# Moving the scratch half of SBUF to the same place within 512 bytes as the activations and split weights

## The chip, the cores and the metric

The kernel runs on one core of one Trainium2 chip. The metric is device time in microseconds (us) of one launch. The engines are TensorE (PE, with its weight loads shown apart as PEld), VectorE (DVE), ScalarE (ACT), GpSimd (POOL) and SyncE (SP), whose queue issues all DMA transfers. SBUF is addressed per partition; a tile's address below is its byte offset in each of the 128 partitions.

## What is computed

Three layers on a sequence of 512 frames with 1024 channels, each a mixer and a feed-forward part with a short causal convolution (`FFN_HIDDEN` = 2816), all in fp32:

```python
x = x + rms_norm(mix(gdn(h @ w_in), ssd(h @ w_in)) @ w_out)      # first layer: delta rule and SSD heads
f = causal_dwconv(rms_norm(x) @ w_up)                            # [512, 5632]
x = x + rms_norm((silu(gate) * up) @ w_down)
x = x + even_mixer(rms_norm(x))        # stick-breaking attention and pooling, then @ w_out_even
x = x + conv_ffn(rms_norm(x))          # @ ffn_w_up, conv, silu(a) * g, @ ffn_w_down
x = x + odd_mixer(rms_norm(x))         # gated linear attention, then @ w_out_odd
x = x + conv_ffn(rms_norm(x))
```

## The kernel before

Activations lie channel-major: a tile is 128 channels by `S` = 512 frames, 2048 bytes a partition (`TILE`). Every large product runs in three passes of single-pass fp32 (`F32R`): the weight is split into a rounded part and its rest, and so is the activation, and `multiply` issues for each block of 128 channels three matmuls of 128 x 128 weights with 512 columns: high weight with high activation (line 253), high weight with low activation (254), low weight with high activation (255). A *unit* is one output tile of 128 channels over `kt` blocks: `kt` = 8 (24 matmuls), or 11 in the down projection (33 matmuls, two units to an output tile). In the first layer's output projection lines 2632 to 2634 do the same.

For each unit SP loads the weights into one of four `raw` buffers, ScalarE writes the rounded copy to `whi` (line 185), VectorE the rest to `wlo` (line 191), two buffers each, ahead of TensorE. `fan` (lines 229 to 231) starts a stage with two or three units side by side; two of them have their split weights in `first_hi`, `first_lo`, so that they can be made while the stage before still uses `whi` and `wlo`. The order of instructions on each engine is written out by hand, with semaphores.

Addresses are given by hand too. `fixed` packs the lasting tiles from the bottom: the stream `X`, the normed input `HH` and `HL` (high and low part), `raw`, `whi`, `wlo`, parameters `par`, constants `cst`, `small`. What is left above is a scratch region that starts at `FREE` and is laid out anew in each stage in steps of `TILE`, and six temporaries that start at `TMP` at its end. In the scratch region lie the high and low parts of the other matmul inputs: `FH`, `FL` (down projections, 48 units), `MH`, `ML` and `PH`, `PL` (output projections of the second and third layer, 8 units each), `DH`, `DL` (half of the first layer's, 8 units), the weights `first_hi`, `first_lo` and `early_hi`, `early_lo`, and all of the heads' tiles. The temporaries are `taps`, or `sq`, `hn`, `ln`, `rs`, in the same place.

In the first layer eight small tables lie above the 48 scratch tiles, at `tab0`; per-head scalars are read from them by VectorE and ScalarE.

The two tiles that the change is about, `multiply`'s moving operand and its weights, are these:

```python
wh, wl = whi[w][:, k * P:(k + 1) * P], wlo[w][:, k * P:(k + 1) * P]
nc.tensor.matmul(a[:, :], wh, tile(hi, k), start=start and k == 0, stop=False)
```

A weight block is 512 bytes a partition and an activation tile 2048, so that each block of a tile begins at the same place within 512 bytes as the tile itself.

Of the kernel before, what the change touches and what calls it, by code (L numbers as in the profile page):

```python
# [25 lines left out]
P = 128  # L26
S = 512
D = 1024
KD = D // P
# [1 line left out]
KF = F // P  # L31
HALF = KF // 2
TILE = 4 * S
LINE = 128
RAW = 4
SPLIT = 2
EPS = 1e-6
# [27 lines left out]
def program(nc, x_in, w8, w11, par_in, cst_in, small_in, out, plan):  # L65
    cols = columns()
    ctx = ExitStack()
    with ctx:

        top = [(nc.sbuf_base + 31) // 32 * 32]  # L70

        def fixed(name, shape, dt=F32):
            t = nc.alloc_sbuf_tensor_at(name, shape, dt, offset=top[0])
            top[0] += (4 * shape[1] + 31) // 32 * 32
            return t

        X = fixed("X", [P, KD * S])
        base_h = top[0]
        HH = fixed("HH", [P, KD * S], F32R)
        HL = fixed("HL", [P, KD * S], F32R)  # L80
        Y = nc.alloc_sbuf_tensor_at("Y", [P, KD * S], F32, offset=base_h)
        raw = [fixed(f"raw{j}", [P, HALF * P]) for j in range(RAW)]
        whi = [fixed(f"whi{j}", [P, HALF * P], F32R) for j in range(SPLIT)]
        wlo = [fixed(f"wlo{j}", [P, HALF * P], F32R) for j in range(SPLIT)]
        par = fixed("par", [P, cols.n])
        cst = fixed("cst", [P, 15 * P])
        small = fixed("small", [P, small_in.shape[1]])
        FREE = (top[0] + LINE - 1) // LINE * LINE
        TMP = (nc.sbuf_usable_end - 6 * TILE) // LINE * LINE

        def place(name, n, offset, dt=F32):
            assert offset >= FREE and offset + 4 * n <= nc.sbuf_usable_end, name
            return nc.alloc_sbuf_tensor_at(name, [P, n], dt, offset=offset)
# [19 lines left out]

        sq = [place(f"sq{j}", S, TMP + j * TILE) for j in range(2)]
        hn = [place(f"hn{j}", S, TMP + (2 + j) * TILE) for j in range(2)]
        ln = place("ln", S, TMP + 4 * TILE)
        rs = place("rs", S, TMP + 5 * TILE)
        squares = place("squares", KD * S, FREE + 24 * TILE)
        taps = [place(f"taps{j}", S, TMP + j * TILE) for j in range(4)]
        FH = place("FH", KF * S, FREE, F32R)  # L120
        FL = place("FL", KF * S, FREE + KF * TILE, F32R)
        assert FREE + 2 * KF * TILE <= TMP
        first_weights = {}
        for at0 in (0, 8, 16):
            first_weights[at0] = [tuple(place(f"first_{n}{at0}_{j}", KD * P, FREE + (at0 + 4 * j + 2 * m) * TILE, F32R)
                                        for m, n in enumerate(("hi", "lo"))) for j in range(2)]
# [1215 lines left out]
        def scratch1(name, n, dt=F32):  # L1342
            t = place(name, n * S, off[0], dt)
            off[0] += n * TILE
            assert off[0] <= FREE + 32 * TILE
            return t
# [4 lines left out]
        Y1 = place("Y1", 8 * S, FREE + 24 * TILE)  # L1351
        sq1 = [place(f"sq1_{j}", S, FREE + (20 + j) * TILE) for j in range(2)]
        tab0 = FREE + 48 * TILE
        t_soft, t_ld, t_exp, t_nbe, t_beta, t_neg, t_sum, t_negsum = (place(n, k, tab0 + 4 * o) for n, k, o in (
            ("t_soft", 128, 0), ("t_ld", 96, 128), ("t_exp", 288, 224), ("t_nbe", 32, 512), ("t_beta", 32, 544),
            ("t_neg", 24, 576), ("t_sum", 32, 600), ("t_negsum", 32, 632)))
        conv_out = scratch1("conv_out", 4)
        l_tab, l_arg, l_soft = (place("l_" + n, S, FREE + k * TILE) for k, n in enumerate(("tab", "arg", "soft")))

# [143 lines left out]
        class Conv:  # L1503
# [14 lines left out]
        l_xt = [at_tile(f"l_xt{j}", k) for j, k in enumerate((45, 41, 43))]  # L1518
        l_x, l_m, l_yt, l_small, l_t, l_vb, l_kd = (at_tile("l_" + n, k) for n, k in (
            ("x", 46), ("m", 47), ("yt", 5), ("small", 6), ("t", 7), ("vb", 3), ("kd", 4)))  # L1520
        l_ors = place("l_ors", S, tab0 + (664 * 4 + LINE - 1) // LINE * LINE)
        l_r, l_state = l_small[:, 0:P], l_small[:, 3 * P:4 * P]
        l_vn = [l_small[:, P:2 * P], l_small[:, 2 * P:3 * P]]

# [1152 lines left out]
        n = dict(next_first=None, u=-1, t=0, sq=0, rms=0, hn=0, h=0, ffn=0, pair=0, scaled=0, ssum=0, add=0, hh=0, tap=0, conv=0, x=0, w8=0, w11=0)  # L2677
# [299 lines left out]
```

## Time and profile before

| | us |
|---|---|
| median of 3 runs (2159.14 to 2168.34) | 2159.37 |
| profiled execution, span from first to last instruction | 2157.8 |
| TensorE busy in it | 2109.7 |
| VectorE busy | 1213.1 |
| ScalarE busy | 906.3 |
| GpSimd busy | 325.6 |

The profiled execution's own time is its span; the median lies 1.6 us above it, about what a launch adds outside the first and last instruction. In a row of the trace a matmul's duration runs into the next one's (the array is pipelined), so how fast matmuls follow one another is read from their starts, or from how many start in a stretch. `L254 PE MATMUL acc<-FL,whi` is line 254 on TensorE, writing `acc` from moving operand `FL` and weights `whi`; buffer numbers are left out.

### The profile page before, as it was taken

To read this page: it belongs to the slowest core of one execution; us is meant where nothing else is said; L and a number is where in the kernel's file an instruction comes from. 1 tells how busy PE (TensorE), PEld (TensorE's weight loads), DVE (VectorE), ACT (ScalarE), POOL (GpSimd) and SP (SyncE) were. 2 spreads that over 40 slices of the span, in tenths; PEclk is the share of its full clock that TensorE was granted. 3 is DMA by queue.
4 is the path that set the end of the run, shared out by engine and by line. 5 is a ranking of instruction groups with operands and counts; after the bars stand their busy time and mean duration, and the time that the engine had idled before them with its cause. 6 is when DMAs were issued, how large, how long until landed. Compare 5 with 4: busy or idle time off the path is not lost.

```text
span 2157.8 us, 26841 instructions
## 1 busy us (share of the span) xinstructions
PE 2109.7 (98%) x9776; PEld 1698.0 (79%) x9776; DVE 1213.1 (56%) x1663; ACT 906.3 (42%) x1282; POOL 325.6 (15%) x266
## 2 busy tenths in 40 slices
PE   6999999999999999999999999999999999999999
PEld 5778888878868888877766888888878878888887
DVE  5898755765366665226544566653354465666522
ACT  6883445434254444224564444442242354444311
POOL 0002121220122222001302122210000011222100
PEclk9999999999999999999999999999999999999999
DMA  7323322122323233221111333232222122323321
GB/s 234 93 77 92 86 74 69 59 69 69 101 65 97 94 94 120 94 86 59 59 40 50 97 94 94 95 116 96 80 77 88 51 78 88 98 97 97 114 94 66
DMA packets 81481, 188.96 MB, mean 88 GB/s; under 512 B 19824, under 2 KB 40432, under 8 KB 81392
## 3 DMA queue, kind: packets, MB, share of 16 engines
q1 hardware_dynamic: 81392, 187.75, 27.6%
q8 instruction: 59, 0.97, 0.2%
q14 instruction: 30, 0.25, 0.0%
HBM read 178.28 MB, written 9.44 MB: 87 GB/s over the span
## 4 chain that ended last, share of the span: by engine, by line
PE 92%; DVE 4%; ACT 2%; issue 1%; DMA 0%; POOL 0%; SPq 0%; ACTq 0%; DVEq 0%; POOLq 0%
PE acc L253 23%; PE acc L255 23%; PE acc L254 23%; PE bank L1726 1%; PE bank L1245 1%; PE bank L229 1%; PE bank L230 1%; PE bank L231 1%; PE acc L2634 1%; PE acc L2633 1%; PE acc L2632 1%; PE bank L2017 1%; PE bank L253 1%; PE bank L255 1%; PE bank L254 1%
## 5 line engine op out<-in xcount | busy, mean ns | idle before, releaser
L253 PE MATMUL acc<-HH,whi 128*128 128x512 f32 x1600 | 642.1, 401 | 7.1 <-DVE wlo L191 4.5
L255 PE MATMUL acc<-HH,wlo 128*128 128x512 f32 x1600 | 624.4, 390 | 0.0
L254 PE MATMUL acc<-HL,whi 128*128 128x512 f32 x1600 | 623.5, 390 | 0.0
L185 ACT ACTIVATE whi<-raw 128x1024 fp32r<-128x1024 f32 (+1 forms) x293 | 324.2, 1108 | 573.5 <-PE acc L255 543.4
L191 DVE TENSOR_TENSOR wlo<-raw,whi 128x1024 fp32r<-128x1024 f32 (+1 forms) x293 | 400.9, 1369 | 287.8 <-ACT whi L185 287.8
L253 PEld LDWEIGHTS acc<-HH,whi 128*128 128x128 f32 x1600 | 301.1, 188 | 74.1 <-DVE wlo L191 11.0
L255 PEld LDWEIGHTS acc<-HH,wlo 128*128 128x128 f32 x1600 | 300.5, 188 | 64.0
L254 PEld LDWEIGHTS acc<-HL,whi 128*128 128x128 f32 x1600 | 301.1, 188 | 62.0 <-issue 4.1
L253 PE MATMUL acc<-FH,whi 128*128 128x512 f32 x528 | 208.9, 396 | 0.0
L255 PE MATMUL acc<-FH,wlo 128*128 128x512 f32 x528 | 208.6, 395 | 0.0
L254 PE MATMUL acc<-FL,whi 128*128 128x512 f32 x528 | 208.5, 395 | 0.0
L388 DVE TENSOR_TENSOR acc<-acc,rs 128x512 f32<-128x512 f32 x150 | 104.8, 699 | 174.8 <-PE acc L255 174.8
L480 POOL TENSOR_TENSOR taps<-taps,taps 128x512 f32<-128x512 f32 x66 | 85.5, 1295 | 507.1 <-DVE taps L466 451.3
L445 ACT ACTIVATE FH<-taps 128x512 f32 (+1 forms) x66 | 41.8, 633 | 199.1 <-POOL taps L480 199.1
L253 PEld LDWEIGHTS acc<-FH,whi 128*128 128x128 f32 x528 | 99.1, 188 | 24.2 <-issue 0.2
L254 PEld LDWEIGHTS acc<-FL,whi 128*128 128x128 f32 x528 | 99.1, 188 | 24.2 <-issue 0.2
L255 PEld LDWEIGHTS acc<-FH,wlo 128*128 128x128 f32 x528 | 99.1, 188 | 24.1
L343 POOL TENSOR_TENSOR hn<-hn,sq 128x512 f32<-128x512 f32 x24 | 36.8, 1532 | 418.6 <-ACT sq L336 418.6
L466 DVE SCALAR_TENSOR_TENSOR taps<-acc,par,taps 128x510 f32<-128x510 f32 x117 | 87.6, 749 | 14.7 <-DVE taps L462 0.5
L485 POOL TENSOR_TENSOR FL<-taps,FH 128x512 f32 (+1 forms) x66 | 85.6, 1297 | 59.9 <-ACT FH L445 59.9
L436 ACT ACTIVATE taps<-acc,par 128x512 f32<-128x512 f32 x117 | 89.1, 762 | 1.6 <-DVE acc L388 1.6
L462 DVE SCALAR_TENSOR_TENSOR taps<-acc,par,taps 128x511 f32<-128x511 f32 x117 | 86.7, 741 | 0.0
(394 smaller groups left out, 2673.1 us busy)
## 6 DMA issues: line engine op xcount, KB each, us to landing
raw<-w SPq DMA_DIRECT2D x257, 512.0 KB, 3.5
raw<-w SPq DMA_DIRECT2D x48, 704.0 KB, 4.0
X<-x SPq DMA_DIRECT2D x4, 512.0 KB, 5.2
x_dram<-small SPq DMA_DIRECT2D x8, 256.0 KB, 4.4
xt_dram<-small SPq DMA_DIRECT2D x8, 256.0 KB, 3.6
a_dram<-l_am SPq DMA_DIRECT2D x8, 256.0 KB, 3.7
l_xt<-xt_dram SPq DMA_DIRECT2D x8, 256.0 KB, 3.5
l_x<-x_dram SPq DMA_DIRECT2D x8, 256.0 KB, 3.3
```

Of the source, the lines that this page charges most:

```text
L185: nc.scalar.activation(hi[:, 0:kt * P], raw[u % RAW][:, 0:kt * P], ACT.Copy).then_inc(w_hi_ready, 1)
L191: nc.vector.tensor_tensor(lo[:, 0:kt * P], raw[u % RAW][:, 0:kt * P], hi[:, 0:kt * P].bitcast(F32), ALU.subtract).then_inc(w_lo_ready, 1)
L253: nc.tensor.matmul(a[:, :], wh, tile(hi, k), start=start and k == 0, stop=False)
L254: nc.tensor.matmul(a[:, :], wh, tile(lo, k), start=False, stop=False)
L255: last = nc.tensor.matmul(a[:, :], wl, tile(hi, k), start=False, stop=stop and k == kt - 1)
L388: nc.vector.tensor_tensor(a[:, :], a[:, :], rs[:, :], ALU.mult).then_inc(scaled, 1)
L436: nc.scalar.activation(taps[j][:, :], a[:, :], ACT.Identity, scale=w(2), bias=w(3)).then_inc(tap_ready, 1)
L445: nc.scalar.activation(o, taps[j - 1][:, :], ACT.Copy).then_inc(fh_ready, 1)
L462: nc.vector.scalar_tensor_tensor(out=taps[j][:, 1:S], in0=a[:, 0:S - 1], scalar=w(1), in1=taps[j][:, 1:S], op0=ALU.mult, op1=ALU.add).then ...
L466: nc.vector.scalar_tensor_tensor(out=taps[j][:, 2:S], in0=a[:, 0:S - 2], scalar=w(0), in1=taps[j][:, 2:S], op0=ALU.mult, op1=ALU.add).then ...
L480: nc.gpsimd.tensor_tensor(taps[2 * b][:, :], taps[2 * b][:, :], taps[2 * b + 1][:, :], ALU.mult).then_inc(prod_ready, 1)
L485: nc.gpsimd.tensor_tensor(o, taps[2 * b][:, :], h.bitcast(F32), ALU.subtract).then_inc(f_ready, 1)
```

## The change

`LINE` goes from 128 to 512, and `FREE` and `TMP` are no longer rounded to a multiple of it, but to a place that is a whole number of `LINE` away from `HH` (`base_h`). An assertion says that the split weights already are. To make room for the 384 bytes that `FREE` moves up, five of the eight tables of the first layer move into columns 1024 to 1175 of `raw[0]`, which the 1024-column weights of that layer leave unused, and `l_ors` takes their place. The addresses, as the two programs have them:

| | before | from `HH`, modulo 512 | after | from `HH`, modulo 512 |
|---|---|---|---|---|
| `HH`, `HL` | 32896, 49280 | 0 | same | 0 |
| `raw`, `whi`, `wlo` (first of each) | 65664, 88192, 99456 | 0 | same | 0 |
| `cst`, `small` | 114400, 122080 | 96 | same | 96 |
| `FREE`: `FH`, `MH`, `first_hi`, `l_blk`, ... | 126208 | 128 | 126592 | 0 |
| `FREE` + n `TILE`: `FL`, `PH`, `DH`, `l_am`, ... | | 128 | | 0 |
| `TMP`: `taps`, `sq`, `hn` | 216960 | 256 | 216704 | 0 |
| `t_soft`, `t_ld` | 224512, 225024 | 128 | 224896, 225408 | 0 |
| `t_nbe`, `t_beta`, `t_neg`, `t_sum`, `t_negsum` | 226560 to 227167 | | in `raw[0]` | |

`HH` itself lies 128 past a multiple of 512. The sequence of instructions on every engine, with its shapes and waits, is the same in both programs; only addresses differ.

```diff
--- before.py
+++ after.py
@@ -31,7 +31,7 @@
 KF = F // P
 HALF = KF // 2
 TILE = 4 * S
-LINE = 128
+LINE = 512
 RAW = 4
 SPLIT = 2
 EPS = 1e-6
@@ -80,13 +80,16 @@
         HL = fixed("HL", [P, KD * S], F32R)
         Y = nc.alloc_sbuf_tensor_at("Y", [P, KD * S], F32, offset=base_h)
         raw = [fixed(f"raw{j}", [P, HALF * P]) for j in range(RAW)]
+        base_w = top[0]
         whi = [fixed(f"whi{j}", [P, HALF * P], F32R) for j in range(SPLIT)]
         wlo = [fixed(f"wlo{j}", [P, HALF * P], F32R) for j in range(SPLIT)]
         par = fixed("par", [P, cols.n])
         cst = fixed("cst", [P, 15 * P])
         small = fixed("small", [P, small_in.shape[1]])
-        FREE = (top[0] + LINE - 1) // LINE * LINE
-        TMP = (nc.sbuf_usable_end - 6 * TILE) // LINE * LINE
+        assert (base_h - base_w) % LINE == 0
+        FREE = top[0] + (base_h - top[0]) % LINE
+        TMP = nc.sbuf_usable_end - 6 * TILE
+        TMP -= (TMP - base_h) % LINE
 
         def place(name, n, offset, dt=F32):
             assert offset >= FREE and offset + 4 * n <= nc.sbuf_usable_end, name
@@ -1351,9 +1354,10 @@
         Y1 = place("Y1", 8 * S, FREE + 24 * TILE)
         sq1 = [place(f"sq1_{j}", S, FREE + (20 + j) * TILE) for j in range(2)]
         tab0 = FREE + 48 * TILE
-        t_soft, t_ld, t_exp, t_nbe, t_beta, t_neg, t_sum, t_negsum = (place(n, k, tab0 + 4 * o) for n, k, o in (
-            ("t_soft", 128, 0), ("t_ld", 96, 128), ("t_exp", 288, 224), ("t_nbe", 32, 512), ("t_beta", 32, 544),
-            ("t_neg", 24, 576), ("t_sum", 32, 600), ("t_negsum", 32, 632)))
+        t_soft, t_ld, t_exp = (place(n, k, tab0 + 4 * o) for n, k, o in (
+            ("t_soft", 128, 0), ("t_ld", 96, 128), ("t_exp", 288, 224)))
+        t_nbe, t_beta, t_neg, t_sum, t_negsum = (raw[0][:, KD * P + o:KD * P + o + k] for k, o in (
+            (32, 0), (32, 32), (24, 64), (32, 88), (32, 120)))
         conv_out = scratch1("conv_out", 4)
         l_tab, l_arg, l_soft = (place("l_" + n, S, FREE + k * TILE) for k, n in enumerate(("tab", "arg", "soft")))
 
@@ -1518,7 +1522,7 @@
         l_xt = [at_tile(f"l_xt{j}", k) for j, k in enumerate((45, 41, 43))]
         l_x, l_m, l_yt, l_small, l_t, l_vb, l_kd = (at_tile("l_" + n, k) for n, k in (
             ("x", 46), ("m", 47), ("yt", 5), ("small", 6), ("t", 7), ("vb", 3), ("kd", 4)))
-        l_ors = place("l_ors", S, tab0 + (664 * 4 + LINE - 1) // LINE * LINE)
+        l_ors = place("l_ors", S, tab0 + 512 * 4)
         l_r, l_state = l_small[:, 0:P], l_small[:, 3 * P:4 * P]
         l_vn = [l_small[:, P:2 * P], l_small[:, 2 * P:3 * P]]
```

## Rows read from the trace of the kernel before

**Rows 1.** The page: busy time, share and count of each engine.

```profile
PE 2109.7 (98%) x9776; PEld 1698.0 (79%) x9776; DVE 1213.1 (56%) x1663; ACT 906.3 (42%) x1282; POOL 325.6 (15%) x266
```

**Rows 2.** The page: chain that ended last, shares by engine.

```profile
PE 92%; DVE 4%; ACT 2%; issue 1%; DMA 0%; POOL 0%; SPq 0%; ACTq 0%; DVEq 0%; POOLq 0%
```

**Rows 3.** Waits of TensorE: waiting line, releaser, total us, times, longest.

```profile
PE bank L1726 <- issue: 6.1, 3, 3.5
...
PE acc L253 <- DVE PL L764: 2.7, 1, 2.7
```

**Rows 4.** Groups by line and form, TensorE: count | busy us, mean ns | idle.

```profile
L254 PE MATMUL acc<-HL,whi 128*128 128x512 f32 x1600 | 623.5, 390 | 0.0
...
L254 PE MATMUL acc<-FL,whi 128*128 128x512 f32 x528 | 208.5, 395 | 0.0
...
L230 PE MATMUL bank<-HL,first_hi 128*128 128x512 f32 x80 | 31.5, 394 | 0.0
...
L254 PE MATMUL acc<-PL,whi 128*128 128x512 f32 x64 | 25.9, 404 | 0.0
...
L2633 PE MATMUL acc<-DL,whi 128*128 128x512 f32 x48 | 18.9, 394 | 0.0
...
L2633 PE MATMUL acc<-HL,whi 128*128 128x512 f32 x48 | 18.7, 389 | 0.0
```

**Rows 5.** Timeline of TensorE, 526 to 565 us: start us, us, line, tiles.

```profile
526.14 0.39 PE L2632 MATMUL acc<-HH,whi 128*128 128x512 f32 x1
...
547.90 0.40 PE L2632 MATMUL acc<-DH,whi 128*128 128x512 f32 x1
...
553.49 0.39 PE L2632 MATMUL acc<-HH,whi 128*128 128x512 f32 x1
...
558.95 0.40 PE L2632 MATMUL acc<-DH,whi 128*128 128x512 f32 x1
...
564.54 0.39 PE L2632 MATMUL acc<-HH,whi 128*128 128x512 f32 x1
```

**Rows 6.** Timeline of TensorE, third FFN: first, last rows of its stretches.

```profile
1802.26 0.80 PE L253 MATMUL bank<-HH,whi 128*128 128x512 f32 x1
...
2031.31 0.40 PE L253 MATMUL acc<-FH,whi 128*128 128x512 f32 x1
...
2154.27 0.40 PE L255 MATMUL acc<-FH,wlo 128*128 128x512 f32 x1
```

**Rows 7.** Windows, third up and down stage: us; PE, PEld, DVE, ACT, POOL busy; PEclk.

```profile
1820.00:2020.00 200.00, 200.00 (x884) 165.48 (x883) 129.00 (x148) 83.52 (x111) 48.75 (x38) 1.00 0.31 99
2035.00:2150.00 115.00, 115.00 (x494) 92.51 (x493) 28.61 (x23) 21.28 (x16) 2.58 (x2) 1.00 0.26 85
```

**Rows 8.** Groups by line and form, VectorE, two SBUF sources.

```profile
L309 DVE TENSOR_TENSOR HL<-normed_x,HH 128x512 fp32r<-128x512 f32 x8 | 5.5, 690 | 0.1
...
L2423 DVE TENSOR_TENSOR DL<-O,DH 128x512 fp32r<-128x512 f32 x8 | 5.1, 684 | 0.0
```

**Rows 9.** Groups by line and form, TensorE with the constants.

```profile
L376 PE MATMUL bank<-squares,cst 128*128 128x512 f32 x16 | 7.5, 591 | 0.0
...
L1214 PE MATMUL acc<-sq,cst 128*128 128x512 f32 x12 | 6.1, 594 | 0.0
```

**Rows 10.** One window over the span, instructions that read `cst` alone: PE busy (count).

```profile
0.00:2158.00 2158.00, 149.19 (x648) 90.01 (x648) 6.82 (x10) 40.19 (x34) 1.00 0.28 88
```

**Rows 11.** DMA issues: tiles, queue, count, KB each, median us to landing.

```profile
raw<-w SPq DMA_DIRECT2D x257, 512.0 KB, 3.5
...
a_dram<-l_am SPq DMA_DIRECT2D x8, 256.0 KB, 3.7
l_xt<-xt_dram SPq DMA_DIRECT2D x8, 256.0 KB, 3.5
...
l_blk<-a_dram SPq DMA_DIRECT2D x8, 64.0 KB, 2.3
xt_dram<-l_blk SPq DMA_DIRECT2D x8, 64.0 KB, 2.9
```

## The prediction

> **What bounds the kernel now.** I read the page's busy times and its chain first. TensorE is busy for 2109.7 of 2157.8 us [rows 1], and 92% of the chain that ended last is TensorE, 4% VectorE [rows 2]. So time goes away mainly where one matmul follows the one before sooner, and nearly all of what is saved there reaches the end. TensorE's own waits are few; the two of [rows 3] are what is not paced by its own rate inside the heads and at the third layer's output projection.
>
> The change removes no instruction and moves none in its order; it changes where operands lie. So the question is whether the rate of the matmuls depends on the place. I asked for the groups by form and compared groups with the same shape, clock and stage that differ only in the operands' places [rows 4]. Where moving operand and weights begin at the same place within 512 bytes (`HL` with `whi`), a matmul shows 390 and 389 ns. Where they lie 128 bytes apart it shows 395 (`FL`), 394 (`first_hi` as weights under `HL`), 394 (`DL`); `PL` shows 404, but that mean holds some matmuls after a wait. It makes no difference which of the two is the one that lies off. These durations run into one another, so I took the rate from starts. The output projection of the first layer is the cleanest place: it has the same line, the same weight buffers and units of 24 matmuls that alternate between `DH` and `HH` [rows 5]. `DH` units take 553.49 - 547.90 = 5.59 and 564.54 - 558.95 = 5.59 us, the `HH` unit between takes 558.95 - 553.49 = 5.46. That is 0.13 / 24 = 5.4 ns a matmul. The 96 matmuls on `HH` ahead of it take 547.90 - 526.14 = 21.76 us, 226.7 ns each, against 232.9 in the `DH` units: 6.2 ns.
>
> The down projections hold two thirds of such matmuls. In the third one, 42 `HH` units (1008 matmuls) run from 1802.26 to 2031.31, 227.2 ns each, and then 528 matmuls on `FH`, `FL` from 2031.31 to the last start at 2154.27, 122.96 / 527 = 233.3 ns each [rows 6]. The surplus is 6.1 ns. The clock is 1.00 in both stretches, the 2.4 GHz level, and TensorE does not idle in either [rows 7], so it is neither clock nor waiting.
>
> **The change part by part.** (1) `FREE` goes from 128 to 0 within 512 of `HH`. The matmuls whose operands then come to the same place are 1584 on `FH` and `FL` (3 x 528), 192 on `PH` and `PL` (3 x 64), as many on `MH` and `ML` and on `DH` and `DL`, which are 8 units of 24 each too, and 240 with `first_hi` or `first_lo` (3 x 80); the counts are those of [rows 4], with three lines to each. The 48 on `early_hi` at the start run right behind a wait and I give them nothing. The surplus is bounded by 5.4 and 6.2 ns from [rows 5]. For the 1584 I take 6.0, near to their own 6.1: 9.5 us. For the other 816 I take 5.5, since the one clean place among them gives 5.4 to 6.2: 4.5 us. The sum is 14.0 us. Some of it meets a wait: the first matmuls on `PH` run into the 2.7 us wait for `PL` [rows 3], and so do the first units on `MH` and `DH` and the first blocks of the five fans, which follow the activation as it is made. I take 160 matmuls at 6 ns as lost there, 1.0 us. What is left is 13.0 us.
>
> The cover for the faster down stage is the work of the other engines: in 115 us of it ScalarE is busy for 21.28 and VectorE for 28.61 us [rows 7], for one and the same number of units, so a stage that is 3% shorter waits for neither.
>
> (2) `TMP` goes from 256 to 0. Its tiles are read by matmuls only together with `cst`, which lies at 96. The pair `squares` with `cst`, 32 apart, takes 591 ns, the pair `sq` with `cst`, 160 apart, 594 [rows 9]. After the change both are 96 apart, a distance that no row shows. 648 matmuls read `cst` [rows 10]; at 3 ns each way that is 2 us in either direction, and I take nothing.
>
> (3) VectorE, ScalarE and GpSimd read and write the moved tiles. VectorE's subtraction with its sources 128 apart (`normed_x`, `HH`) takes 690 ns and with both at the same place (`O`, `DH`) 684 [rows 8]. I see no dependence beyond 6 ns and cost this at nothing. If these 6 ns were real they would lie beside matmuls.
>
> (4) The five tables in `raw[0]` are read by as many instructions of the same shape as before. Nothing is loaded there while they live, since that layer's loads end at column 1024. I cost them at nothing.
>
> (5) DMA transfers that end in the scratch region start 128 bytes past a multiple of 256 now, and at a multiple of 256 before. In each head of the first layer four of them follow one another (`l_am` out, `l_blk` in, `l_blk` out, `l_xt` in), 3.7, 2.3, 2.9 and 3.5 us to landing [rows 11]. The weights have always been loaded to such an odd place, twice as many bytes in 3.5 us [rows 11], so I cost this at nothing, with the bound among the rivals.
>
> The sum against the profiled execution is 2157.8 - 13.0 = 2144.8 us of span, and against the median, 1.6 us above it, **2146.4 us**, which is 0.6% faster. No change can be told from a measurement of this kernel within about 0.5%, or 10.8 us.
>
> **The rivals.** *The surplus belongs to the region, not to the place within 512.* Every slow pair of [rows 4] has one operand in the packed part below and one in the scratch part above, and every fast pair has both below. A cost of reading from two far regions, or of tiles just written by other engines, would fit as well. Then nothing changes: 2159.4. In favour is that the rows can't part the two; against it is that the step is a constant 5.4 to 6.2 ns whichever operand is off and whichever engines wrote it (`DL` by VectorE, `FL` by GpSimd, `first_hi` by ScalarE). The Trainium skill, "TensorE: Matmul & The Clock Gate", section "Step-by-step: what each phase is for", says that TensorE has two independent read ports of SBUF, so that loading the next weights takes no read bandwidth from the running matmul. By that rule the place of one operand against the other would not matter at all, and the time would be this rival's; rows 5 show a difference that the rule has no cause for. I give it 0.13.
>
> *Only a part comes.* Half of the surplus is the place and half something else of these stages, or the new distance of 96 to `cst` costs its 2 us and more of the rest falls on waits. Then 13.0 becomes about 6.5: 2152.9. Against it is that `HH` and `DH` units differ in nothing but the operand. I give it 0.06.
>
> *Slower: the head transfers of the first layer.* If a transfer that starts off a multiple of 256 bytes takes up to half as long again, the chain of four in a head grows by half of 12.4 us [rows 11], 6.2 us. TensorE waits unexplained three times in the heads, 6.1 us in total [rows 3], at the line that reads `l_xt`; three such waits grown by 6.2 are 18.6 us, and 2146.4 + 18.6 = 2165.0. It decides from 13.0 / 3 = 4.3 us a chain. Against it stands the weights' own 3.5 us at an odd place. The Trainium skill, "DMA: Bandwidth & Descriptors", section "How a descriptor splits into AXI transactions", states that a transaction must start at a multiple of 256 bytes, so a descriptor that starts elsewhere needs one more; by it a 512-byte piece would need three and not two, which is the half assumed here. No row of this trace shows that lengthening. I give it 0.03.
>
> **How the numbers follow.** My forecast, that the surplus goes, has 0.78. Its own range: 2400 matmuls at 5.4 ns, less 1.5 on waits and 2 on `cst`, give 9.5 us, so 2149.9; at 6.2 with 2 us from `cst` and 0.3 lost, 16.6 us, so 2142.8. The remaining 0.78 is spread by the rivals: 2159.4 (0.13), 2152.9 (0.06), 2165.0 (0.03). From 2143 to 2153 lies all but a little of the forecast and most of the partial case, some 0.81. Faster by over 0.5% needs more than 10.8 us: nine in ten of the forecast's cases, 0.70. Slower by over 0.5% needs more than the slower rival's 5.6 us, a third of it and small mishaps: 0.02. The rest, 0.28, is within 0.5%.
>
> **What would show it.** In the changed kernel `FL` with `whi`, `first_hi` and `DL` should show 389 to 390 ns, as `HL` does; `DH` and `HH` units should both take 5.46 us; the third down projection should take about 119.8 us from first to last start, and not 122.96. The groups of `HL` with `whi` must stay, and so must `sq` with `cst` within 3 ns, and the four transfers of a head. The prediction is wrong if `FL` stays at 395 (the region), or if it falls and TensorE idles more by as much, at `l_xt` above all.

## The result

The changed kernel runs at 2150.11 us (median of 6 runs, 2149.37 to 2152.83). Its ratio to the kernel before is 0.9936 with a 95% interval of 0.9918 to 0.9955, and in a second measurement (the run e11 below) 0.9928, 0.9911 to 0.9945. It is faster, by 0.6 to 0.7%. To read the ratio, one has to know that the kernel before, run beside it, took 2168.39 us (median of 6 runs, 2159.14 to 2168.97): two of the three times shown ahead of the prediction are its short ones near 2159, but most of its executions take 2165 to 2170, and the median of 25 later ones was 2167.26. The forecast of 2146.4 was too low by 3.7 us. That is inside the 2143 to 2153 that the prediction gave 0.81, but 0.2 us above the forecast's own range, which ends at 2149.9. Against the kernel before the gain was larger than forecast.

The page of the changed kernel shows TensorE as the bound, as before [rows 1]:

```profile
PE 2098.5 (98%) x9776; PEld 1699.6 (79%) x9776; DVE 1212.0 (56%) x1663; ACT 906.0 (42%) x1282; POOL 326.6 (15%) x266
```

The groups by form (line numbers are 3 higher up to the first layer's tables and 4 behind them) answer to [rows 4], [rows 8] and [rows 9]:

```profile
L257 PE MATMUL acc<-HL,whi 128*128 128x512 f32 x1600 | 625.3, 391 | 0.0
...
L257 PE MATMUL acc<-FL,whi 128*128 128x512 f32 x528 | 205.4, 389 | 0.0
...
L233 PE MATMUL bank<-HL,first_hi 128*128 128x512 f32 x80 | 31.2, 390 | 0.0
...
L257 PE MATMUL acc<-PL,whi 128*128 128x512 f32 x64 | 25.6, 399 | 0.0
...
L2637 PE MATMUL acc<-HL,whi 128*128 128x512 f32 x48 | 18.7, 389 | 0.0
L2637 PE MATMUL acc<-DL,whi 128*128 128x512 f32 x48 | 18.7, 389 | 0.0
...
L379 PE MATMUL bank<-squares,cst 128*128 128x512 f32 x16 | 7.5, 592 | 0.0
...
L1217 PE MATMUL acc<-sq,cst 128*128 128x512 f32 x12 | 6.1, 594 | 0.0
...
L312 DVE TENSOR_TENSOR HL<-normed_x,HH 128x512 fp32r<-128x512 f32 x8 | 5.5, 686 | 0.1
...
L2427 DVE TENSOR_TENSOR DL<-O,DH 128x512 fp32r<-128x512 f32 x8 | 5.1, 685 | 0.0
```

`FL`, `first_hi` and `DL` now take 389 to 390 ns as `HL` does (its large group shows 391); `PL` lost 5 ns too and keeps its slow matmuls behind a wait. The two pairs with `cst` and VectorE's two subtractions show what they did, within 4 ns. On TensorE's timeline, the starts that answer to [rows 5] (the first four) and [rows 6]:

```profile
548.43 0.39 PE L2636 MATMUL acc<-DH,whi 128*128 128x512 f32 x1
...
553.87 0.39 PE L2636 MATMUL acc<-HH,whi 128*128 128x512 f32 x1
...
559.31 0.39 PE L2636 MATMUL acc<-DH,whi 128*128 128x512 f32 x1
...
564.75 0.39 PE L2636 MATMUL acc<-HH,whi 128*128 128x512 f32 x1
...
1795.78 0.79 PE L256 MATMUL bank<-HH,whi 128*128 128x512 f32 x1
...
2024.78 0.39 PE L256 MATMUL acc<-FH,whi 128*128 128x512 f32 x1
...
2144.23 0.39 PE L258 MATMUL acc<-FH,wlo 128*128 128x512 f32 x1
```

Units on `DH` and on `HH` both take 5.44 us now, where `DH` took 5.59. The third down projection takes 2144.23 - 2024.78 = 119.45 us from first to last start instead of 122.96, 226.7 ns a matmul, and its up projection 229.00 as against 229.05. The waits of [rows 3] are where they were, and no longer than before but for 0.2 us:

```profile
PE bank L1730 <- issue: 5.9, 3, 3.5
...
PE acc L256 <- DVE PL L767: 2.9, 1, 2.9
```

The head transfers of [rows 11], median us to landing in the last column, did not get longer:

```profile
a_dram<-l_am SPq DMA_DIRECT2D x8, 256.0 KB, 3.4
l_xt<-xt_dram SPq DMA_DIRECT2D x8, 256.0 KB, 3.3
...
l_blk<-a_dram SPq DMA_DIRECT2D x8, 64.0 KB, 2.3
xt_dram<-l_blk SPq DMA_DIRECT2D x8, 64.0 KB, 3.0
```

But the span went only from 2157.8 to 2147.8 us, 10.0 and not 13.0, although the three down projections alone gave 3.45, 3.51 and 3.51, 10.5 us together. What took some back is seen in windows of 10 us in which the mean granted clock (PEclk) is below 1.00 (stretch; PE, PEld, DVE, ACT, POOL busy with counts; PEclk; DMA share; GB/s). In the changed kernel:

```profile
170.00:180.00 10.00, 7.73 (x49) 7.00 (x48) 5.96 (x16) 2.81 (x4) 2.57 (x2) 0.84 0.56 153
180.00:190.00 10.00, 10.00 (x58) 8.91 (x57) 6.98 (x14) 1.79 (x4) 1.30 (x1) 0.82 0.25 78
...
630.00:640.00 10.00, 6.81 (x21) 5.09 (x20) 5.77 (x8) 5.67 (x8) 4.18 (x4) 0.71 0.15 52
640.00:650.00 10.00, 10.00 (x44) 8.22 (x43) 6.38 (x8) 3.48 (x6) 1.69 (x2) 0.95 0.33 105
...
1580.00:1590.00 10.00, 8.92 (x31) 6.29 (x30) 8.54 (x11) 4.45 (x9) 0.00 (x0) 0.83 0.24 84
...
1740.00:1750.00 10.00, 7.14 (x24) 5.56 (x24) 5.47 (x7) 4.66 (x6) 0.00 (x0) 0.83 0.32 103
```

and in the kernel before, with the stretch around 635 us beside them:

```profile
160.00:170.00 10.00, 9.12 (x48) 8.21 (x49) 9.36 (x18) 1.79 (x3) 2.31 (x3) 0.83 0.67 159
...
220.00:230.00 10.00, 6.48 (x29) 5.26 (x28) 6.04 (x18) 3.70 (x6) 0.84 (x1) 0.86 0.47 93
...
630.00:640.00 10.00, 6.82 (x30) 5.33 (x29) 5.60 (x8) 5.51 (x8) 4.32 (x4) 1.00 0.17 52
...
1750.00:1760.00 10.00, 10.00 (x38) 8.01 (x38) 4.57 (x6) 3.88 (x6) 1.09 (x1) 0.85 0.24 85
```

At 632 us both kernels wait for `wlo`, for 3.2 us. The changed one comes back at 1.2 GHz for a while and starts 21 matmuls in the window, the one before 30. What each window lacks of 1.00, times its 10 us, is full-speed time lost: 10.2 us in the changed kernel, 5.1 in the one before (with its 0.97 at 230 to 240 and 0.98 at 1740 to 1750 us; all else is at 1.00). So 5.1 us of some 15 that were saved went back to the lower clock, and 10.0 were left.

### The profile page after: what moved, and what is told of

Read it like the earlier page. It is cut to its first block, busy times and chain, and to the rows that moved or that the text cites. A ratio compares the mean times of both kernels' runs of the same rounds, so it can differ in the third digit from the quotient of the medians.

```text
span 2147.8 us, 26841 instructions
## 1 busy us (share of the span) xinstructions
PE 2098.5 (98%) x9776; PEld 1699.6 (79%) x9776; DVE 1212.0 (56%) x1663; ACT 906.0 (42%) x1282; POOL 326.6 (15%) x266
## 4 chain that ended last, share of the span: by engine, by line
PE 92%; DVE 4%; ACT 2%; issue 1%; DMA 0%; POOL 0%; SPq 0%; DVEq 0%; ACTq 0%
PE acc L256 23%; PE acc L258 23%; PE acc L257 23%; PE bank L1248 1%; PE bank L232 1%; PE bank L1730 1%; PE bank L234 1%; PE bank L233 1%; PE acc L2636 1%; PE acc L2637 1%; PE acc L2638 1%; PE bank L2021 1%; PE bank L256 1%; PE bank L258 1%; PE bank L257 1%
## 5 line engine op out<-in xcount | busy, mean ns | idle before, releaser
L483 POOL TENSOR_TENSOR taps<-taps,taps 128x512 f32<-128x512 f32 x66 | 85.5, 1296 | 508.5 <-DVE taps L469 453.5
```

The lines of the kernel that those rows point to most:

```text
L483: nc.gpsimd.tensor_tensor(taps[2 * b][:, :], taps[2 * b][:, :], taps[2 * b + 1][:, :], ALU.mult).then_inc(prod_ready, 1)
```

## The experiments

**e1: the kernel before, unchanged.** No edit.

> The kernel before once more, nothing changed. Its six runs lay at 2159 (two) and 2168 to 2169 us (four), with nothing between. Theory clock: the upper level is the same work with more short stretches at TensorE's lower clock level (1.2 GHz) behind waits; then a profile at 2168 shows FL with whi at 395 ns as before, a mean granted clock below 0.998 and about 9 us more in a few places after a wait. Theory memory: the upper level comes from slower transfers; then the clock stays at 0.998 and TensorE's idle time grows by 9 us. Against the kernel before the ratio is 1.000 within 0.005 by either.

It ran at 2165.65 us (10 runs, 2158.57 to 2168.46), ratio 0.9991 (0.9976 to 1.0006). Its profile, like that of before, is a short one, 2156.9 us of span at a mean granted clock of 0.998, so by itself it could not part the two theories. The next three, on the same chip, did.

**e2: the scratch region and the tables, not the temporaries.** In the changed kernel:

```diff
-        TMP = nc.sbuf_usable_end - 6 * TILE
-        TMP -= (TMP - base_h) % LINE
+        TMP = (nc.sbuf_usable_end - 6 * TILE) // 128 * 128
```

> The scratch region moves as in the change and the five tables with it, the temporaries stay 256 from HH. Theory place: FL, first_hi, PL, ML and DL show 389 to 390 ns and the time is that of the changed kernel, 2150 us within 2. Theory region: a pair of operands in the packed and the scratch part costs 395 ns wherever it begins, FL stays at 395, and the gain came from the temporaries: 2159 to 2168 us.

2150.17 us, ratio 0.9922 (0.9892 to 0.9953), with `first_hi`, `ML` and `DL` at 389 to 390 ns, `PL` at 399 as in the changed kernel, and `FL`:

```profile
L256 PE MATMUL acc<-FL,whi 128*128 128x512 f32 x528 | 205.4, 389 | 0.0
```

All of the gain is there without the temporaries.

**e3: the temporaries only.** In the kernel before:

```diff
-        TMP = (nc.sbuf_usable_end - 6 * TILE) // LINE * LINE
+        TMP = nc.sbuf_usable_end - 6 * TILE
+        TMP -= (TMP - base_h) % 512
```

> The temporaries move to the place of HH within 512, the scratch region and the tables stay as before. Theory place: no fp32r matmul reads them, FL stays at 395 ns, the time is that of the kernel before within 2 us, and sq with cst stays at 594 ns within 3. If the temporaries' place matters to VectorE, ScalarE or GpSimd, the groups of taps (741, 749, 762, 1295 ns) change and the time with them.

2168.06 us, ratio 1.001 (0.9993 to 1.0027). `FL` stays at 395 ns, and the groups of `taps` take 741, 748, 761 and 1296 ns, as before within 1. The temporaries' place is worth nothing that can be measured.

**e4: the five tables only.** In the kernel before, the lines of the change that place the tables in `raw[0]`, and nothing else.

> Only the five tables of the first layer move into the unused columns of the first raw buffer. The same instructions read them in the same shapes: l_am 344 ns, l_vb 691 ns, and the time of the kernel before within 2 us by the theory of the place; if the tables' new home clashes with the loads of weights, these groups grow and the heads of the first layer (150 to 350 us) get longer.

2163.15 us, ratio 0.9995 (0.9976 to 1.0014). The median is 4 us below the 2167.26 beside it, more than the 2 us expected; five of its ten executions have a clock of 0.997 or 0.998, and the ratio tells no difference. The instructions that read the moved tables take 343 and 690 ns, as was expected:

```profile
L1647 DVE SCALAR_TENSOR_TENSOR l_am<-bank,raw,l_e 128x128 f32<-128x128 f32 x32 | 9.0, 343 | 0.0
...
L1890 DVE TENSOR_TENSOR l_vb<-bank,raw 128x512 f32<-128x512 f32 x8 | 5.5, 690 | 0.7
```

So the gain is the scratch region's alone. These runs also gave what e1 had left open. Mean granted clock and span of the profile of before, a short one, and of e4, whose profile is a long one:

```profile
core 0: 2157.8 us, clock 0.998
```

```profile
core 0: 2166.8 us, clock 0.993
```

The two kernels have the same matmul rates; between them lie 9.0 us. The mean clock differs by 0.005, which is 0.005 x 2160 = 10.8 us at full speed (the third digit leaves 2 us either way). TensorE's idle time, span less busy, should be 9 us more by the theory of the memory, and is not: 2157.8 - 2109.7 = 48.1 us before and, by the page of e4, 2166.8 - 2118.3 = 48.5 us:

```profile
PE 2118.3 (98%) x9776; PEld 1704.6 (79%) x9776; DVE 1213.7 (56%) x1663; ACT 905.9 (42%) x1282; POOL 324.7 (15%) x266
```

Where the 9.0 us lie is seen in windows behind two of TensorE's waits. The kernel before:

```profile
470.00:480.00 10.00, 10.00 (x62) 8.28 (x61) 7.62 (x13) 1.60 (x3) 5.49 (x4) 1.00 0.17 54
...
645.00:655.00 10.00, 10.00 (x46) 8.29 (x45) 6.46 (x8) 4.50 (x6) 2.59 (x2) 1.00 0.31 105
```

and e4 in the same stretches:

```profile
470.00:480.00 10.00, 10.00 (x46) 8.01 (x46) 6.75 (x11) 2.14 (x3) 4.15 (x3) 0.80 0.08 14
...
645.00:655.00 10.00, 10.00 (x39) 8.04 (x39) 6.20 (x7) 4.29 (x6) 1.67 (x2) 0.84 0.26 69
```

At the same two places the one stays at 1.00 and the other comes back at a mean of 0.80 and 0.84 and starts fewer matmuls. At a third, the wait that ends at 227 to 230 us, the clock falls in both, but for longer in e4 (0.97 before and 0.74 in e4 at 230 to 240 us). That the longer time goes with more time at 1.2 GHz behind the same waits is shown by these profiles; what decides in an execution whether the clock falls at a wait is open.

For the size of the gain, profiles have to be compared at the same mean clock. e2, to be held against e4:

```profile
core 0: 2150.3 us, clock 0.993
```

is 2166.8 - 2150.3 = 16.5 us shorter at 0.993. At 0.995, e9 (below, `FL` at its old rate) against the changed kernel gives 2163.3 - 2147.8 = 15.5, and against the profile of e11, also at 0.995 and on e9's chip, 2163.3 - 2146.6 = 16.7:

```profile
core 0: 2163.3 us, clock 0.995
```

```profile
core 0: 2147.8 us, clock 0.995
```

Executions without a profile give the same: at 0.994, five of the kernel before have a mean of 2166.2 us and three of the changed kernel 2150.4, 15.8 less.

**e5: the split weights 128 bytes off the normed input.** In the changed kernel, with the scratch region and the temporaries then laid at the weights' place:

```diff
+        top[0] += 128
         raw = [fixed(f"raw{j}", [P, HALF * P]) for j in range(RAW)]
...
-        FREE = top[0] + (base_h - top[0]) % LINE
-        TMP = nc.sbuf_usable_end - 6 * TILE
-        TMP -= (TMP - base_h) % LINE
+        FREE = top[0] + (base_w - top[0]) % LINE
+        TMP = nc.sbuf_usable_end - 6 * TILE
+        TMP -= (TMP - base_w) % LINE
```

> The changed kernel with raw, whi, wlo and all above them 128 bytes further up, and the scratch part and temporaries at the weights' place: now HH and HL lie 128 from whi and wlo, all in the packed part, and FL lies at their own place. Theory place: HL with whi rises from 390 to 395 ns, its steps from 227 to 233, for 4944 matmuls, 30 us, and the 240 with first_hi go back to 394 ns, 1.3 us: 2150 + 31 = 2181 us; FL with whi stays at 389. Theory region: nothing in the packed part changes, HL stays at 390, 2150 us.

2175.73 us, ratio 1.0035 (1.0023 to 1.0048), some 25 us more than the changed kernel. The groups:

```profile
L257 PE MATMUL acc<-HL,whi 128*128 128x512 f32 x1600 | 632.1, 395 | 0.0
...
L257 PE MATMUL acc<-FL,whi 128*128 128x512 f32 x528 | 205.4, 389 | 0.0
...
L233 PE MATMUL bank<-HL,first_hi 128*128 128x512 f32 x80 | 31.5, 394 | 0.0
```

The cost moved to the pairs that were put apart, inside the packed part, and left `FL`, whose operands still lie in two parts. The theory of the region falls. The forecast of 2181 was 5 us too high. It counted 5184 matmuls; with 264 on `HH`, `HL` that write `bank` and 96 more in the fans and the first layer's output projection, 5544 are put apart, and 2175.7 - 2150.1 = 25.6 over these is 4.6 ns each instead of 6. In the third up projection a matmul takes (2050.05 - 1815.40) / 1008 = 232.8 ns from start to start, 5.6 more than before; where the rest of the difference went is not shown.

**e6: everything up by 256 bytes.**

```diff
-        top = [(nc.sbuf_base + 31) // 32 * 32]
+        top = [(nc.sbuf_base + 31) // 32 * 32 + 256]
```

> The changed kernel with every tile 256 bytes further up, so that all begin 384 past a multiple of 512 and not 128; distances stay. Theory of the place against one another: HL and FL with whi stay at 389 to 390 ns, 2150 us within 2. Rival, the place in absolute terms: both rise or fall by some 5 ns, 30 to 40 us in the total.

2149.43 us, ratio 0.9912 (0.9896 to 0.9929), and the rates are the same:

```profile
L257 PE MATMUL acc<-HL,whi 128*128 128x512 f32 x1600 | 624.5, 390 | 0.0
...
L257 PE MATMUL acc<-FL,whi 128*128 128x512 f32 x528 | 205.4, 389 | 0.0
```

As the period turns out to be 256 (e8), this shift alone says little of the absolute place, but e5 does: there the operands of `FL` begin at a multiple of 256 and here 128 past one, and it takes 389 ns in both.

**e7: the constants too.**

```diff
+        top[0] += (base_h - top[0]) % LINE
         cst = fixed("cst", [P, 15 * P])
```

> The changed kernel with cst and small moved up by 416 bytes, from 96 to 0 within 512 of HH; nothing above moves. 648 matmuls read cst. If the place matters to plain fp32 matmuls as it does to fp32r ones (some 6 ns), squares with cst falls from 591 to 585 and the total by up to 4 us, 2146; if those are bound by their own rate of 428 ns from start to start, nothing changes: 2150 within 2. I expect the second.

2150.74 us, ratio 0.9912 (0.9896 to 0.9929), the same as e6. The pairs with `cst`, now at the same place, take what they did at 32, 96 and 160 bytes apart:

```profile
L380 PE MATMUL bank<-squares,cst 128*128 128x512 f32 x16 | 7.5, 591 | 0.0
...
L1218 PE MATMUL acc<-sq,cst 128*128 128x512 f32 x12 | 6.1, 594 | 0.0
```

**e8, e9, e10: the scratch region 256, 32 and 384 bytes from `HH`.** In the changed kernel, with the edit of e2 and

```diff
-        FREE = top[0] + (base_h - top[0]) % LINE
+        FREE = top[0] + (base_h + 256 - top[0]) % LINE
```

and 32 or 384 in the place of 256.

> The changed kernel with the scratch region 256 bytes from HH within 512, the temporaries 256 as before. Theory place with any distance alike: FL with whi at 395 ns, time of the kernel before, 2159 to 2168. If the cost follows the distance, FL lies above 395 or, with a period of 256, at 390 and the time at 2150.

> The changed kernel with the scratch region 32 bytes from HH within 256, the temporaries as before the change. Theory place with period 256 and any distance alike: FL with whi at 395 ns, its steps at 233. If only a distance of half the period costs, FL is at 389 to 390.

> The scratch region 384 bytes from HH within 512, which is 128 within 256. Theory place with period 256: FL at 395 ns and steps of 233 as in the kernel before. Rival, a period of 512 in which only 128 is bad: 389 to 390 ns.

e8 ran at 2150.88 us, ratio 0.9914 (0.9898 to 0.9931), as fast as the change; e9 and e10, one run each, at 2165.13 and 2160.5. `FL` in e8, e9 and e10:

```profile
L256 PE MATMUL acc<-FL,whi 128*128 128x512 f32 x528 | 205.4, 389 | 0.0
```

```profile
L256 PE MATMUL acc<-FL,whi 128*128 128x512 f32 x528 | 208.6, 395 | 0.0
```

```profile
L256 PE MATMUL acc<-FL,whi 128*128 128x512 f32 x528 | 208.5, 395 | 0.0
```

At 256 bytes apart a matmul is as fast as at 0, against e8's first theory; at 32 and at 384 it costs the full surplus. So what counts is the place within 256 bytes, and 32 bytes cost as much as 128. Other distances were not tried.

**e11: the changed kernel again**, no edit.

> The changed kernel once more. Theory: the gain of the place is 14 to 16 us where the stretches at the lower clock are alike, so the ratio to the kernel before, over its two levels, is 0.992 within 0.002 and the profile has FL at 389 ns. Rival: the gain is the 13.0 us that was forecast or less, 0.994 or above.

2149.34 us, ratio 0.9928 (0.9911 to 0.9945), and `FL` at 389 ns. Its value agrees with the theory, but the interval holds the rival's 0.994 too; the comparisons at like clock above are what tells them apart.

**e12: the changed kernel with its wait at 632 us filled.** In the up projection's TensorE code:

```diff
+                    if i is None and m == 5 and c["fan"] == 3:
+                        pe.wait_ge(acc_read, c["t"])
+                        busy(accum(c, m), HH, 12)
                     if m >= c["fan"]:
```

> The changed kernel with 12 matmuls on HH more, which fill 2.7 of the 3.2 us that TensorE waits at 632 us for wlo at the start of the first up projection; the unit behind overwrites their result, so the output is the same. Theory clock: no stretch at the lower clock follows at 634 to 650 us, TensorE's clock is 1.00 there, and the time falls by 2 to 4 us against the changed kernel run beside it, to about 2147. Rival: the waits and the upper level have another cause, the time stays at 2150 or rises by the filling.

2153.64 us (6 runs, 2146.96 to 2154.74), ratio 0.9944 (0.9927 to 0.9961), beside e11's 2149.34. The profile, taken of the fastest of these runs, shows the filling (`L221`, twelve matmuls) and what is left of the wait:

```profile
632.85 2.88 PE L221 MATMUL acc<-HH 128*128 128x512 f32 x12
636.21 0.50 PE L256 MATMUL acc<-HH,whi 128*128 128x512 f32 x1 [0.47 <-DVE wlo L194]
```

and the window that answers to that of the changed kernel above:

```profile
630.00:640.00 10.00, 9.53 (x43) 7.56 (x42) 5.64 (x8) 4.64 (x8) 4.09 (x4) 1.00 0.18 52
```

The clock stays at 1.00 (in the next window too) behind the filled wait, as the theory had it, and this execution is the shortest of the six (2145.2 us of span). But the kernel before and e9, without the filling, stayed at 1.00 behind this wait too (0.71 is the changed kernel's), so one execution does not show that the filling did it. And the median did not fall; three runs lie at 2154 to 2155. These have a mean granted clock of 0.992, the profiled one 0.996, so they were longer at the lower clock elsewhere or at the same place; where is not known. The filling is no gain.

## Why the prediction was right, and where it was wrong

**The mechanism was right.** The surplus of matmuls whose operands begin at different places went away in every group named, down to the rate of `HL` with `whi`, and the signs that were listed (`FL` at 389, `DH` and `HH` units alike, the third down projection near 119.8 us) came as stated. e2 shows that this alone is the gain, e5 that it follows the operands and not the part of SBUF. Only the period was another: the prediction spoke of 512 bytes, as the change does, and e8 and e10 show 256.

**The step that failed is "The sum against the profiled execution ... and against the median".** It took the 13.0 us off one profile, at a mean granted clock of 0.998, and off a median that was a short execution too, and so put the time that TensorE spends at 1.2 GHz at the same in both kernels, without a row for it; the wait of 3.2 us for `wlo` at 632 us, behind which the clock fell in the changed kernel, is not among the waits that it read. The runs show that it was not the same: from profile to profile the loss to the lower clock rose from 5.1 to 10.2 us. None of the twelve executions of the changed kernel (the six of the result and the six of e11) has a clock above 0.996, nor has any of the sixteen of e2, e6, e7 and e8 with the same matmul rates, while 13 of the 46 executions of the kernel before beside the experiments have 0.997 or 0.998. Why the changed kernel does not come to that clock stays open. So its absolute time came out 3.7 us above the forecast, while against the kernel before, most of whose executions are at 0.991 to 0.994, more was gained than the forecast 13.0 us: 15.5 to 16.7 at like clock, and 18.3 between the two medians, which is partly how often each clock was met. That the ratio of 0.9936 lies near the forecast's 2146.4 / 2159.37 = 0.9940 is in part luck, since the base and the changed time were both forecast too low.

**Term (1) was mis-sized, and the loss to waits did not come.** The 1584 matmuls on `FH` and `FL` were taken at 6.0 ns; they gained 233.3 - 226.7 = 6.6, 10.5 us instead of 9.5. `DH` units gained 5.59 - 5.44 = 0.15 us, 6.2 ns a matmul instead of 5.5. The 240 with `first_hi` and `first_lo` gained about 4 (394 to 390). With 6.2 taken for all of the 576 and 4 for the 240 the sum is 10.5 + 3.6 + 1.0 = 15.1 us, as against 14.0. The 1.0 us taken off for waits isn't seen: the two waits of [rows 3] changed by 0.2 us, and TensorE's idle time as a whole went from 48.1 to 2147.8 - 2098.5 = 49.3, of which 0.9 is its first wait of all (11.5 to 12.4 us). 15.1 stands 0.4 to 1.6 below what the like-clock pairs show; the mean clock has three digits, and 0.001 of it is 2 us, so the rest can't be told from nothing. Two readings are off without bearing on the sum: [rows 4] gives three lines of 48 on `DH`, `DL`, and the other 48 of the 192 write `bank`; and what is spread by the rivals is 0.13 + 0.06 + 0.03 = 0.22, not the "remaining 0.78".

**The terms at nothing held.** `cst` pairs stayed within 1 ns, also where e7 laid them at the same place (term 2); VectorE's subtractions stayed within 4 ns, and e3 is the kernel before (term 3); e4 too (term 4); the four transfers of a head took 3.4, 2.3, 3.0 and 3.3 us as against 3.7, 2.3, 2.9 and 3.5 (term 5). So the slower rival falls: 128 bytes off a multiple of 256 no lengthening is seen in these medians, where the Trainium skill, "DMA: Bandwidth & Descriptors", section "How a descriptor splits into AXI transactions", would have one more transaction to a piece of 512 bytes. The part rival falls too, since no group kept a part of its surplus. And the statement of the Trainium skill, "TensorE: Matmul & The Clock Gate", section "Step-by-step: what each phase is for", that loading the next weights takes no read bandwidth from the running matmul, does not cover what e5 shows: with `HH` and `HL` where they were and the weights, and all above them, 128 bytes further up, `HL` goes from 390 to 395 ns, while `FL`, moved along with the weights, stays at 389. That the loads and the moving reads meet in SBUF is a guess that fits; no run tried it.

## What to carry to other kernels

Where a kernel is bound by fp32r matmuls of 512 columns, look at the addresses of the two operands: let them begin at the same place within 256 bytes. The surplus is 3% of each matmul that is off, it shows as 5 ns between groups of one shape in the list by form, and here it took 384 bytes of padding, and a new place for five tables, to remove. Before a small gain is priced, take the mean granted clock of the profile beside its span, and compare profiles at the same clock: here a difference of 0.005 went with 9 us, more than half of what the change gives at like clock.

## What the runs showed of the hardware that was not expected

The cost has a period of 256 bytes, and in the distances tried no degrees: 32 and 128 bytes apart both show 395 ns, 0 and 256 both 389. The fp32r matmuls show it; 128 x 512 matmuls in plain fp32 with `cst` took 591 to 594 ns at all four distances that they met (0, 32, 96 and 160 bytes). And two kernels with the same matmul rates lay 9 us apart, with TensorE at 1.2 GHz for longer behind the same waits.
